# Two transformer blocks on one core: the order of VectorE's, ScalarE's and TensorE's work around the products of the second block is changed

### Which function is being tuned?

```python
def second_block(x, ...):
    for l in range(DEPTH_2):                       # 2 layers
        mix = token_mixers(x, ...)
        x = layer_norm(DN_ALPHA * x + mix, ln1_g[l], ln1_b[l])
        ffn = grouped_moe(x, w_router, router_bias, moe_w1[l], moe_w3[l], moe_w2[l])
        x = layer_norm(DN_ALPHA * x + ffn, ln2_g[l], ln2_b[l])
    return x
def token_mixers(...):
    h = jnp.einsum('bsd,de->bse', x, w_in)         # c_q, c_kv, stick-breaking, sliding, differential
    ...
    gates = jax.nn.sigmoid(jnp.einsum('bsd,de->bse', x, w_gate) + b_gate).reshape(b, s_len, N_BRANCH, D_MODEL)
    merged = (gates[:, :, 0] * jnp.einsum('bsw,wd->bsd', o_a, w_br_a)
              + gates[:, :, 1] * jnp.einsum('bsw,wd->bsd', o_b, w_br_b)
              + gates[:, :, 2] * jnp.einsum('bsw,wd->bsd', o_c, w_br_c)
              + gates[:, :, 3] * jnp.einsum('bsw,wd->bsd', o_d, w_br_d))
    return jnp.einsum('bsd,de->bse', merged, w_out)
def grouped_moe(x, w_router, router_bias, w1, w3, w2):
    scores = jax.nn.sigmoid(jnp.dot(xt.astype(jnp.float32), w_router.astype(jnp.float32)))
    biased = (scores + router_bias.astype(jnp.float32)).reshape(t, N_GROUPS, EXPERTS_PER_GROUP)
    group_score = lax.top_k(biased, GROUP_SCORE_TOP)[0].sum(-1)
    g_sel = jnp.argmax(group_score, axis=-1).astype(jnp.int32)   # one of 8 groups of 4 experts
    local = lax.top_k(in_group, TOP_K)[1]                        # two experts of it
    ...
        hid = jax.nn.silu(xb @ w1[e]) * (xb @ w3[e])
        return hid @ w2[e]
```

### What was edited?

Nothing is computed otherwise; the order of the instructions on VectorE, ScalarE and TensorE and the PSUM banks of six jobs change. `se` is ScalarE, `ve` VectorE, `pe` TensorE.

Banks: the values product takes banks 2, 3, the query product 6, 7; the output product and the turn after it exchange most of theirs.

```diff
-        J_MQ = jobs.take(2, 3)
+        J_VTOK = jobs.take(2, 3)
         J_MKV = jobs.take(4, 5)
-        J_VTOK = jobs.take(6, 7)
+        J_MQ = jobs.take(6, 7)
...
-        J_OUT2 = jobs.take(0, 1, 2, 3)
-        J_XT2 = jobs.take(4, 5, 6, 7)
+        J_OUT2 = jobs.take(4, 5, 1, 6)
```

```diff
+                rounds(L, DENSE_AT["out", 1])
                 half_outputs(5)
-                rounds(L, DENSE_AT["out", 1], DENSE_AT["out", 2])
                 for i in range(4):
                     se.wait_ge(merged2_ready, L * 4 + i + 1)
                     act(MERGED2_HI[:, 2 * i:2 * i + 2, :], MERGED2[:, 2 * i:2 * i + 2, :], ACT.Copy).then_inc(merged2_rounded, 1)
-                rounds(L, DENSE_AT["out", 3])
+                rounds(L, DENSE_AT["out", 2], DENSE_AT["out", 3])
...
-                for t in range(2):
-                    se.wait_ge(x_normed, L * 4 + t + 1)
-                    act(X_PARTS[:, 0, t, :], X[:, t, :], ACT.Copy).then_inc(x_rounded, 1)
-                    if t == 0:
-                        se.dma_start(IOTA[:, :], io["iota"].partition_broadcast(P)).then_inc(iota_loaded, 16)
-                    job = J_XT2[2 * t + 1]
+                se.wait_ge(x_normed, L * 4 + 1)
+                se.dma_start(IOTA[:, :], io["iota"].partition_broadcast(P)).then_inc(iota_loaded, 16)
+                for t, i in ((0, 0), (0, 1), (1, 1)):
+                    job = J_XT2[2 * t + i]
                     filled(se, at(L, job))
-                    for k in range(4, KD):
-                        last = act(TOKENS[:, k, t * P:t * P + P], PS[job[0]][:, (k - 4) * P:(k - 3) * P], ACT.Identity,
+                    for k in range(4 * i, 4 * i + 4):
+                        last = act(TOKENS[:, k, t * P:t * P + P], PS[job[0]][:, k % 4 * P:(k % 4 + 1) * P], ACT.Identity,
                                    scale=LN_COLS[:, 0, k:k + 1], bias=LN_COLS[:, 1, k:k + 1])
                     last.then_inc(*free(job))
+                    if i:
+                        act(X_PARTS[:, 0, t, :], X[:, t, :], ACT.Copy).then_inc(x_rounded, 1)
...
                 for n in range(N_HIDDEN + 1):
                     if n:
                         evac(HIDT[:, (n - 1) % 2, :], J_TURN[n - 1], PS[J_TURN[n - 1][0]][:, 0:T])
+                    if n == N_HIDDEN and L < LAYERS - 1:
+                        rounds(L + 1, 0, 1)
...
                 if L < LAYERS - 1:
-                    rounds(L + 1, 0, 1)
                     normed_features(J_XT3)
```

```diff
                         nc.vector.reduce_sum(row_sum[:, b, :], q, X_AXIS).then_inc(df_squares_ready, 1)
+                        if n == 5:
+                            subtracts(L, DENSE_AT["out", 0])
                         ve.wait_ge(df_rstd_ready, L * 2 + b + 1)
...
                     outputs(n)
                     if n < 5:
+                        if n < 4:
+                            subtracts(L, 21 + 2 * n)
                         scores(n + 1)
                         if n == 4:
                             gated(0)
-                        if n < 4:
-                            subtracts(L, 21 + 2 * n)
                         weights(n + 1)
-                subtracts(L, DENSE_AT["out", 0])
+                subtracts(L, DENSE_AT["out", 1])
                 gated(2)
-                subtracts(L, DENSE_AT["out", 1])
                 for i in range(4):
                     gated(3, [i])
                     if i:
...
+                def normed_features(J, before_last):
 
                     for i in range(4):
+                        if i == 2:
+                            before_last()
                         ve.wait_ge(x_hi_ready, 4 + L * 4 + i + 1)
...
                         if half:
                             variance(t)
                             normalise_tokens(t, 0)
-                            if t == 0:
-                                subtract_rounded(0)
-                for t in range(2):
-                    job = J_XT2[2 * t]
-                    full_at(job)
-                    for k in range(4):
-                        last = ts(TOKENS[:, k, t * P:t * P + P], PS[job[0]][:, k * P:(k + 1) * P], LN_COLS[:, 0, k:k + 1],
-                                  LN_COLS[:, 1, k:k + 1], ALU.mult, ALU.add)
-                    last.then_inc(*free(job))
+                job = J_XT2[2]
+                full_at(job)
+                for k in range(4):
+                    last = ts(TOKENS[:, k, P:2 * P], PS[job[0]][:, k * P:(k + 1) * P], LN_COLS[:, 0, k:k + 1],
+                              LN_COLS[:, 1, k:k + 1], ALU.mult, ALU.add)
+                last.then_inc(*free(job))
+                subtract_rounded(0)
                 subtract_rounded(1)
```

```diff
+                nc.vector.drain()
+                nc.vector.reduce_max(GROUP, PAIR[:, :, 0:6], X_AXIS)
...
+                ve.drain().then_inc(picks_ready, 1)
                 mine = BIASED.rearrange("p g (j o) -> p g j o", o=1).to_broadcast([P, 16, 4, 4])
                 other = BIASED.rearrange("p g (o i) -> p g o i", o=1).to_broadcast([P, 16, 4, 4])
                 tt(CMP, other, mine, ALU.is_gt)
                 tt(CMP2, other, mine, ALU.is_equal)
-                ve.drain()
-                nc.vector.reduce_max(GROUP, PAIR[:, :, 0:6], X_AXIS)
-                tri = col("tri", 0, 16).rearrange("p (o j i) -> p o j i", o=1, j=4).to_broadcast([P, 16, 4, 4])
-                tt(CMP2, CMP2, tri, ALU.mult)
...
-                tt(CMP, CMP, CMP2, ALU.add)
...
-                nc.vector.reduce_sum(RANK, CMP, X_AXIS)
...
-                ts(RANK, RANK, 1.5, None, ALU.is_lt)
...
-                tt(RANK, RANK, scores2, ALU.mult)
...
-                ve.drain().then_inc(picks_ready, 1)
-                tt(RANK, RANK, PICK.rearrange("p (g o) -> p g o", o=1).to_broadcast([P, 16, 4]), ALU.mult)
...
+                def expert_weights():
+                    tri = col("tri", 0, 16).rearrange("p (o j i) -> p o j i", o=1, j=4).to_broadcast([P, 16, 4, 4])
+                    tt(CMP2, CMP2, tri, ALU.mult)
+                    ve.drain()
+                    tt(CMP, CMP, CMP2, ALU.add)
+                    ve.drain()
+                    nc.vector.reduce_sum(RANK, CMP, X_AXIS)
...
+                        ts(GW[:, t, 0:EXPERTS], rank[:, t, :], GMAX[:, 4 + t:5 + t], 0.5, ALU.mult, ALU.mult)
+                    ve.drain()
+                    own = GW[:, :, 0:EXPERTS].rearrange("p t (g e) -> p t e g", e=PER_GROUP)
+                    nc.vector.reduce_sum(GW[:, :, EXPERTS:], own, X_AXIS)
...
                 for c in (slice(0, BANK), slice(BANK, PLACE_COLS)):
+                    if c.start:
+                        expert_weights()
                     for t in range(2):
                         last = ts(PLACE[:, t, c], IOTA[:, c], SLOT[:, t:t + 1], None, ALU.is_equal)
                     last.then_inc(places_ready, 1)
```

VectorE, seam and end:

```diff
+                    if n == N_HIDDEN and L < LAYERS - 1:
+                        subtracts(L + 1, 0)
                     for step in SCATTERS[n]:
                         add(*step)
                     if DOWN_DONE[n] is not None:
...
+                    if (t, half) == (1, 0):
+                        normalise_tokens(0, 1)
...
                 if L < LAYERS - 1:
-                    for t in range(2):
-                        normalise_tokens(t, 1)
-                    subtracts(L + 1, 0)
-                    normed_features(J_XT3)
-                    subtracts(L + 1, 1)
+                    normalise_tokens(1, 1)
+                    normed_features(J_XT3, lambda: subtracts(L + 1, 1))
                 else:
-                    for t in range(2):
-                        normalise_tokens(t, 1)
-                        ve.drain()
-                        residual([t])
+                    ve.drain()
+                    residual([0])
+                    normalise_tokens(1, 1)
+                    ve.drain()
+                    residual([1])
```

```diff
@@ -2880,8 +2893,6 @@
                                 last = tr(ps[:, a * T + t * P:a * T + t * P + P], X[:, t, k * P:k * P + P], ident[:, :])
                             if t:
                                 last.then_inc(*full(J[i]))
-                    for job in J:
-                        taken(job)
...
-                if L == 0:
-                    for t in range(2):
-                        emptied(pe, J_XT[2 * t])
-                        emptied(pe, J_XT[2 * t + 1])
                 outs = [take(J_C[t])[:, 0:416] for t in range(2)]
-                for i in range(2):
-                    tokens_half(outs, "c", i, 416, X_HI, HT_LO, J_C if i else None, x_parts_ready)
+                halves = [split_unit("c", i, 4, 416) for i in range(2)]
+                for k, t in [(k, t) for t in range(2) for k in range(KD)] if L == 0 else [(k, t) for k in range(KD) for t in range(2)]:
+                    x_parts_ready(k, t)
+                    own, (w_hi, w_lo) = slice(t * P, t * P + P), halves[k // 4]
```

(103 more changed lines are left out.)

### What did one profiled run look like?

One profiled execution on the slowest core, in us unless ns is written; L12 is line 12 of the kernel. 1 busy time (PEld: TensorE's weight loads), 2 busy tenths in 40 slices (PEclk: granted clock), 3 DMA queues, 4 the chain that ended last, 5 costly groups with the idle time before them and its releaser, 6 DMA issues.

```text
span 2393.5 us, 26618 instructions
## 1 busy us (share of the span) xinstructions
PE 2196.9 (92%) x11048; PEld 1577.9 (66%) x11048; DVE 979.8 (41%) x1557; ACT 607.9 (25%) x977; POOL 36.8 (2%) x82
## 2 busy tenths in 40 slices
PE   5999999999997989999988789999799988899997
PEld 3667778746785779879988653334499877533343
DVE  3333332536433256555556631122466456311213
ACT  3111222321212044444542210111235432100110
POOL 0000000100000000000000000000000000000000
PEclk9999999999997999999999989999899999899999
DMA  9555332212220145525424168879254341578892
GB/s 370 233 211 211 151 122 88 88 71 106 106 106 0 71 159 182 188 101 176 140 90 141 48 271 343 340 312 401 93 170 139 107 158 48 235 303 342 327 387 110
DMA packets 53879, 433.48 MB, mean 181 GB/s; under 512 B 7168, under 2 KB 8448, under 8 KB 17536
## 3 DMA queue, kind: packets, MB, share of 16 engines
q1 hardware_dynamic: 49904, 423.35, 46.3%
q10 hardware_dynamic: 3856, 8.42, 1.0%
HBM read 430.71 MB, written 1.05 MB: 180 GB/s over the span
## 4 chain that ended last, share of the span: by engine, by line
PE 57%; issue 36%; DVE 3%; ACT 1%; DVEq 1%; DMA 1%; POOL 1%; POOLq 0%; SPq 0%; ACTq 0%
PE bank L2563 17%; PE bank L3211 9%; PE bank L2556 7%; PE bank L3213 5%; PE bank L3264 5%; PE bank L3266 3%; PE bank L2500 1%; PE bank L3279 1%; PE bank L2707 1%; PE bank L3175 1%; PE bank L2665 1%; DMA ring<-in_early 1%; PE bank L3230 1%; PE bank L3243 1%; PE bank L2677 1%
## 5 line engine op out<-in xcount | busy, mean ns | idle before, releaser
L2563 PE MATMUL bank<-X_HI,ring_lo 128*128 128x256 f32 x1472 | 268.0, 282 | 14.9 <-DVE ring_lo L2001 12.8
L2563 PE MATMUL bank<-HT_HI,W_HI 128*128 128x512 f32 (+1 forms) x704 | 239.6, 340 | 9.4 <-DVE ring_lo L1644 5.1
L2563 PE MATMUL bank<-HT_HI,ring_lo 128*128 128x512 f32 (+1 forms) x704 | 240.6, 342 | 0.0
L2563 PEld LDWEIGHTS bank<-X_HI,ring_lo 128*128 128x128 f32 x1472 | 228.0, 188 | 17.8 <-DVE ring_lo L2001 14.2
L2563 PE MATMUL bank<-HT_LO,W_HI 128*128 128x512 f32 (+1 forms) x704 | 238.5, 339 | 0.0
L2563 PE MATMUL bank<-HT_LO,ring_lo 128*128 128x256 f32 x736 | 207.2, 281 | 0.0
L1058 ACT ACTIVATE W_HI<-ring 128x2048 fp32r<-128x2048 f32 x66 | 126.3, 1914 | 294.2 <-PE bank L2563 229.0
L3211 PE MATMUL bank<-ring,TOKENS 128*128 128x512 f32 x416 | 191.8, 605 | 3.7 <-issue 3.7
L2451 DVE SCALAR_TENSOR_TENSOR tmp<-th,bank 128x256 f32<-128x256 f32 x50 | 21.1, 421 | 411.7 <-ACT th L1434 411.7
L1644 DVE TENSOR_TENSOR ring_lo<-ring,W_HI 128x2048 fp32r<-128x2048 f32 x66 | 151.0, 2289 | 52.2 <-ACT W_HI L1058 52.1
L2001 DVE TENSOR_TENSOR ring_lo<-ring,ring_lo 128x2048 fp32r<-128x2048 f32 (+2 forms) x64 | 142.2, 2231 | 45.0 <-ACT ring_lo L1252 42.7
(11 more groups left out here) (482 smaller groups left out, 3190.0 us busy)
## 6 DMA issues: line engine op xcount, KB each, us to landing
ring<-in_early SPq DMA_DIRECT2D x64, 2048.0 KB, 8.4
ring<-in_l_moe_in SPq DMA_DIRECT2D x38, 2048.0 KB, 12.7
ring<-in_l_dense SPq DMA_DIRECT2D x62, 1024.0 KB, 4.9
ring<-in_l_moe_out SPq DMA_DIRECT2D x12, 2048.0 KB, 11.9
slot<-in_l_moe_in SPq DMA_DIRECT2D x10, 2048.0 KB, 9.4
HT<-in_l_moe_in SPq DMA_DIRECT2D x8, 2048.0 KB, 11.0
slot_xg<-in_l_moe_in SPq DMA_DIRECT2D x8, 2048.0 KB, 11.0
ring<-in_l_moe_out SPq DMA_DIRECT2D x14, 1024.0 KB, 11.4
```

Source lines behind the costliest of these rows:

```text
L2563: last = mm(out, a, b, start=start and n == 0, stop=stop and n == 2)
```

### How long did it take before?

| | before |
|---|---|
| time, median of 3 runs | 2393.62 us (2386.3 to 2402.07) |
| profiled execution | 2395.3 us, span 2393.5 us |
| PE (TensorE matmul) busy | 2196.9 us, 92% |
| DVE (VectorE) busy | 979.8 us, 41% |
| ACT (ScalarE) busy | 607.9 us, 25% |
| granted TensorE clock, mean | 0.969 |
| DMA | 433.48 MB, 181 GB/s |

### What did the forecast say?

TensorE, busy 92% of the span, sets the end, so only its idle time can be won. Terms 4 + 8 + 5 + 3 + 8 + 3 - 2 = 29 us gave 2364 us, range 2350 to 2381.

### What happened to the run time?

The kernel now needs 1.1% less time.

The changed kernel takes 2366.23 us (median of 4 executions, 2365.48 to 2369.17) against 2390.52 us before (4 executions): ratio 0.9893, 95% interval 0.9855 to 0.9931. So the change saves 24 to 27 us, 1.1 to 1.2%.

What follows compares the result with a forecast made beforehand.

Steps and rivals of the forecast that it cites:

- The five parts it aimed at: TensorE's waits at weight-unit subtractions, placement sums, normalised-token transposes, layer seam and first output product: 48.6 us in all.
- Router choice and norms: Expert ranks leave the way to the picks, 4 us; token tile 0's norm chain hides behind tile 1's product, 8.
- Unit splits: TensorE's waits for VectorE's subtractions of weight units: 8 of 12.8 us back, the part seen least well.
- Output banks: Banks come free earlier for the first output product: 5 of 5.9 us of wait back.
- Seam: Between the layers, the product stops waiting for all four banks but needs both weight units: 3 of 7.6 us back.
- Smaller moves: Transposes behind the scores and one branch product ahead of the last outputs: 3 us gained.
- The gather: Costs about 2 us because the expert weights now come before VectorE's evacuations.
- The strongest way to no gain: Across the two layers, waits only move and two new stalls come; the time ends near 2398 us.
- The two stalls that it named: Delayed evacuations stall the gather; next-layer unit rounding precedes the last conversions in ScalarE's queue; 2 us or more each.

Runs made afterwards that it cites:

- the remainder: Kernel before plus only the new banks, the later stick-breaking turn, one earlier branch product and the output units' order of rounding and subtraction: 2386.83 us, ratio 0.9971.
- the filled wait: Kernel before with 16 small identity matmuls put ahead of layer 0's first product, where TensorE waits 2.25 us: 2395.04 us, one execution.

### Why was the prediction right?

The main cause of the gain is that TensorE stands still for 28.1 us less in the two layers, 85.4 instead of 113.5 us, at places that do not depend on each other. Four parts of the change, three put back singly and the remainder tried alone, moved its idle time by 9.4, 6.8, 5.2 and 8.3 us, together 29.7. The forecast of 2364 us against 2366 measured, with its sum of 29 us, has the mechanism right: the waits are worth their time and do not only move. That the sum came out so near is partly luck. The five parts it aimed at, 28 us by forecast, took 18.9 us off TensorE's waits; waits that the sum did not hold or held too low made up for them. The forecast also held that idle time is all there is to win, and the first product of layer 0 won 2.5 us of busy time as well, through the clock.

- Router choice and norms, 12 us forecast: the wait ahead of the placement sums fell from 11.4 to 7.6 us, 3.8 as forecast (4). The wait ahead of the token turns fell from 10.9 to 5.4 us, 5.5 where 8 were forecast: token tile 1's own chain of additions, statistics and scaling stays behind the product in the new order. Put back together they cost 9.4 us of idle time and about 8.5 us of time.
- Unit splits (VectorE's subtraction that a weight unit needs before TensorE can use it), 8 of 12.8 us: all 12.8 at the gate products went, but 6.4 us came back under another name. The score products, which arrive sooner, wait for ScalarE to read a gate out of their bank, and that read-out stands behind the rounding of a unit (1.9 us) in ScalarE's queue. With the subtraction of the second gate unit alone put back, the 12.8 us return and the 6.4 vanish, 6.8 us of idle time net.
- Output banks, 5 of 5.9 us: this term was mis-sized, it brought 1.4 us of idle time. The forecast's reading of the old wait was right: the first part of the operand was ready 2.6 us before the bank came free. But the change also brings TensorE to the product sooner. From the scaling of the last attention outputs its branch products take 9.3 instead of 14.7 us in layer 0, and VectorE's way to the operand (gate multiplies, additions, rounding, subtraction) 11.5 instead of 15.0, so the product, its banks free, now waits 4.5 us in two layers for VectorE's split of the merged sums. In time even less is left: in three of four instances (two layers in each of two traces of the changed kernel) the first matmuls behind that wait ran at half clock, and from the branch products to the end of the output product it took 25.8 to 26.0 us, and 24.7 in the fourth, against 25.2 before.
- Seam, 3 us: too high, 1.8. The wait of the first product fell from 7.6 to 5.8 us, and the subtraction of the second unit now ends it, as forecast. The wait of the feature turns, 4.6 us before, was 4.1 in one trace of the changed kernel and 4.9 in the other, so no gain is shown there.
- First product of layer 0: it was not in the sum at all and is worth about 5 us, from the turn of the tokens to its end 12.8 instead of 17.8 us. The wait of 2.3 us went, and with it the half clock that followed: the product takes 9.15 instead of 11.69 us.
- Smaller moves, 3 us: the stick-breaking turn no longer waits 1.7 us, and the last outputs wait 1.0 instead of 3.0, so 3.7 us. The values product no longer waits 2.4 us for its banks; the sum did not hold that.
- The gather, -2 us: a cost came, but not by the forecast way. TensorE does not wait for the later evacuations; idle time in the stretch of gather, gates and first expert product is 4.7 to 5.2 us, against 4.7 to 4.8 under the old order. The stretch is longer mainly through the clock (0.69 granted in the long instances): in eight instances with the new router order it took 26.6 to 30.4 us, 29.0 in the mean, and in eight with the old one 27.4 to 27.6. That is some 3 us lost in two layers. It comes with the norms and the router: with these alone put back the stretch took 27.6 and 27.4 us.

The strongest way to no gain, that the waits only move, showed at two places, 6.4 us at the scores and 4.5 us at the output product. The two stalls that it named did not come: the gather's idle time stayed within half a microsecond of the old, and TensorE's wait for the converted expert results, behind the earlier rounding of the next layer's units, was 1.6 us against 1.9.

### What carries over to other kernels?

List the bottleneck engine's waits by place and follow for each what else the same releaser feeds: a bank that comes free early is worth little when the operand comes just behind it from the same late engine, and a product that arrives early meets the next read-out in a queue. Waits at separate places add up, and undoing one part at a time with the idle time as the measure shows it well below the scatter of the times: here the idle time repeated within 0.9 us, the executions of one kernel lay up to 16 us apart. Behind a stall look for matmuls that run at half clock too, and don't count on that loss or its recovery: it differed between executions of one kernel.

### What did the runs show of the hardware?

- A stall of 2.25 us ahead of layer 0's first product, behind two shorter ones of 0.75 and 1.69 us, was followed by half the clock (1.2 instead of 2.4 GHz) in its first matmuls. With matmuls of the identity in the gap the clock stayed at 1.00, and the product took 9.16 instead of 11.69 us. The Trainium skill, "TensorE: Matmul & The Clock Gate", section "HAM oscillation — how this bites in real kernels", describes products that start throttled after a wait for data, there a longer wait for DMA; the trace shows the same here after 2.25 us.
- A stall does not always do this. A wait of 2.9 us ahead of the output product left the clock at 1.00 in both layers of the kernel before; in the kernels with the new banks the wait there was 1.9 to 2.3 us, and half clock followed it in five instances of twelve.
- Stalls of some 2.2 us at the gate products were followed by half clock in some traces and not in others: with idle time of 9.4 to 10.0 us throughout, that stretch took 103.7 us in the kernel before, 105.3 and 106.7 with the old subtraction order in the changed kernel, 105.2 and 105.8 with the filled wait. Without these stalls the changed kernel took 100.9 to 101.0 us three times and 102.5 at a granted clock of 0.98 once. The same page of the Trainium skill, section "What's actually happening", calls the number of throttled matmuls at a kernel's start run-variable; here a stretch inside the kernel varies too, the gather in layer 0 of one and the same kernel between 29.78 and 27.60 us.
- What decides when the half clock comes is not shown. The longer gather stretch comes with the new order of the norms and the router; no run tells which instruction in it does that.
